# A two-layer diffusion backbone on eight cores: five sample value blocks moved behind the prompt's output projection, two groups instead of one between the samples' taps, and the first MLP block squared by ScalarE

## The edit

Five of the samples' twelve value blocks (5 to 9) leave section B and take the place of the five empty steps between the prompt's output projection and its first MLP block in section C; an attention unit then waits for the value block that it reads and no longer for the last one. In the samples' tap stretch two groups instead of one stand between parts, with fewer groups ahead of it (4 instead of 8) and behind each half (9 instead of 16); six of the groups that were left for after the samples' second pointwise projection (`pw2`) go between its two tiles, and the layer norm of the second tile starts six steps nearer to its last group. The ReLU of the prompt's first MLP block is written to PSUM and squared by ScalarE; VectorE did the product from a copy in SBUF, as it still does for blocks 1 to 3.

```diff
-    main += [("rk", "halo", m) for m in range(2)] + [("v", 1, b) for b in (0, 1, 10, 11, 2, 3, 4, 5, 6, 7, 8, 9)]
+    main += [("rk", "halo", m) for m in range(2)] + [("v", 1, b) for b in (0, 1, 2, 3, 4, 10, 11)]
...
-    main = linear(0, "wo") + [("idle",)] * 5 + b0[0] + b0[1] + b0[2]
+    main = linear(0, "wo") + [("v", 1, b) for b in (5, 6, 7, 8, 9)] + b0[0] + b0[1] + b0[2]
...
-    part, plan, rest = conv_part(1, b1[1] + b1[2] + b1[3], 8, 1, 16, len(main))
+    part, plan, rest = conv_part(1, b1[1] + b1[2] + b1[3], 4, 2, 9, len(main))
     main += part
-    main += linear(1, "pw2")
-    plans += [plan] + [norm((1, "pw2", t), after(main, ("lin", 1, "pw2", 0, t, 7)) + 1 + 6 * t, 1, 1) for t in range(2)]
-    main += rest
+
+    second = linear(1, "pw2")
+    main += second[:8] + rest[:6] + second[8:]
+    plans += [plan] + [norm((1, "pw2", t), after(main, ("lin", 1, "pw2", 0, t, 7)) + 1 + 0 * t, 1, 1) for t in range(2)]
+    main += rest[6:]
...
-    HT_ORDER = [x for x in STEPS if x[0] == "hid" and x[1:3] == (0, 0)]
+    HT_ORDER = [x for x in STEPS if x[0] == "hid" and x[1:3] == (0, 0) and x[3] > 0]
...
     def square_by_dve(step):
         _, s, l, f, t, m = step
-        return s == 0 and l == 0
+        return s == 0 and l == 0 and f > 0
...
                 if s == 0:
                     q.wait_ge(v_set, ("v", 0, 7))
                 else:
-                    q.wait_ge(v_set, ("v", 1, 9))
-                    q.wait_ge(vc_in, "vc")
+                    if blk == "ctx":
+                        q.wait_ge(vc_in, "vc")
+                    else:
+                        q.wait_ge(v_set, ("v", 1, e))
                     q.wait_ge(const_set, "va_ones")
```

## The program it belongs to

```python
def latent_window_attention(q, k, v, k_ctx, v_ctx, sink):   # samples
    ...                     # each block of 128 queries reads 3 key blocks and 256 context keys
    p = jax.nn.softmax(logits, axis=-1).astype(v.dtype)
    o = (jnp.einsum('bnhgqs,bnshd->bnqhgd', p[..., :band], vb)
         + jnp.einsum('bnhgqc,bchd->bnqhgd', p[..., band:band + n_ctx], v_ctx))

def conformer_conv(h, pw1_w, pw1_b, dw_w, dw_b, cn_g, cn_b, pw2_w, pw2_b):
    a, gte = jnp.split(h @ pw1_w + pw1_b, 2, axis=-1)
    u = a * jax.nn.sigmoid(gte)
    u = lax.conv_general_dilated(u, ...) + dw_b              # depthwise, 31 taps
    u = jax.nn.silu(layer_norm(u, cn_g, cn_b))
    return u @ pw2_w + pw2_b

def sq_relu_mlp(h, w1, b1, w2, b2):
    return jnp.square(jax.nn.relu(h @ w1 + b1)) @ w2 + b2

for i in range(DEPTH):      # DEPTH = 2; the same weights for prompt (p) and samples (s)
    ...                     # hp, hs = modulated yp, ys; op, os_ = token mixer (attention or convolution)
    yp = post_norm_update(yp, op, g1p, ln1_g[i], ln1_b[i])   # layer_norm(alpha*x + gate*out)
    ys = post_norm_update(ys, os_, g1s, ln1_g[i], ln1_b[i])
    yp = post_norm_update(yp, sq_relu_mlp(modulate(yp, sh2p, sc2p), *mw), g2p, ln2_g[i], ln2_b[i])
    ys = post_norm_update(ys, sq_relu_mlp(modulate(ys, sh2s, sc2s), *mw), g2s, ln2_g[i], ln2_b[i])
```

## The kernel as it stood

| | |
|---|---|
| time, median of 3 executions | 1622.54 us (1617.74 to 1702.6) |
| profiled execution, its own time | 1617.42 us |
| span in the profile, slowest core (core 7) | 1615.9 us |
| spans of the eight cores | 1604.8 to 1615.9 us |
| TensorE busy with matmuls | 1480.5 us (92%) |
| VectorE busy | 734.3 us (45%) |
| ScalarE busy | 781.2 us (48%) |
| GpSimd busy | 344.8 us (21%) |
| chain that ended last, by engine | TensorE 73%, ScalarE 8%, issue 7%, DMA 5%, VectorE 4%, GpSimd 2% |

### Profiler output for the unedited kernel

The page is one execution under the profiler, slowest core; times in us unless marked ns, Lnnn a source line. Parts: engine busy times, 40 slices in busy tenths (PEclk is TensorE's granted clock), DMA queues, the critical chain, the costliest instruction groups (busy, mean ns, idle before and its releaser), DMA issues.

```text
span 1615.9 us, 32378 instructions; the slowest of 8 cores (1604.8 to 1615.9 us)
## 1 busy us (share of the span) xinstructions
PE 1480.5 (92%) x12068; PEld 740.3 (46%) x12068; DVE 734.3 (45%) x1298; ACT 781.2 (48%) x1281; POOL 344.8 (21%) x431
## 2 busy tenths in 40 slices
PE   1899888999999999999989999999998999999996
PEld 0444432343345446555655455465444444444444
DVE  0245765656655865311333457521142448522217
ACT  0657366645543646134170667524244456852347
POOL 1044821100002543001211045400021116200011
PEclk9999998999999999999999999999999999999998
DMA  9978750178444459454225242435134434554402
GB/s 173 271 173 136 112 81 1 27 130 138 73 113 101 83 91 161 86 88 71 49 36 104 53 79 53 79 55 99 33 63 72 88 69 79 129 106 79 79 1 105
DMA packets 29784, 146.10 MB, mean 90 GB/s; under 512 B 3136, under 2 KB 5696, under 8 KB 15936
## 3 DMA queue, kind: packets, MB, share of 16 engines
q0 software_dynamic: 22896, 121.06, 43.9%
q1 hardware_dynamic: 6736, 22.97, 4.2%
HBM read 250.38 MB, written 10.49 MB: 161 GB/s over the span
## 4 chain that ended last, share of the span: by engine, by line
PE 73%; ACT 8%; issue 7%; DMA 5%; DVE 4%; POOL 2%; ACTq 0%; DVEq 0%; POOLq 0%; SPq 0%
PE ps L687 32%; PE ps L697 22%; PE ps L721 7%; PE ps L743 4%; DMA RING<-W 3%; ACT ps L817 2%; PE ps L711 2%; PE ps L637 2%; PE ps L670 2%; POOL ARENA L1157 1%; PE ps L709 1%; ACT ARENA L793 1%; ACT HS L762 1%; PE ps L618 1%; DMA ARENA<-xT 1%
## 5 line engine op out<-in xcount | busy, mean ns | idle before, releaser
L687 PE MATMUL ps<-ARENA,RING 128*128 128x512 bf16 (+2 forms) x2368 | 475.4, 354 | 4.1 <-DVE ARENA L1041 2.0
L687 PEld LDWEIGHTS ps<-ARENA,RING 128*128 128x128 bf16 x2368 | 226.5, 98 | 224.3 <-issue 24.1
L697 PE MATMUL ps<-HP,RING 128*128 128x512 bf16 x1024 | 237.7, 382 | 7.1 <-issue 2.6
L697 PE MATMUL ps<-HS,RING 128*128 128x352 bf16 (+1 forms) x1280 | 237.1, 342 | 7.3 <-ACT ARENA L819 7.2
L1041 DVE SCALAR_TENSOR_TENSOR ARENA<-ps,COEF,ARENA 128x352 f32<-128x352 f32 (+2 forms) x208 | 130.4, 632 | 213.3 <-PE ps L687 212.9
L817 ACT ACTIVATE ps<-ps,VEC 128x512 f32<-128x512 f32 (+1 forms) x224 | 134.5, 600 | 186.7 <-PE ps L697 184.2
L1126 POOL DMA_DIRECT2D RING<-W x97 | 53.8, 556 | 727.1 <-PE ps L687 290.0
L1041 DVE SCALAR_TENSOR_TENSOR RP<-ps,COEF,RP 128x512 f32<-128x512 f32 x160 | 119.7, 749 | 142.6 <-PE ps L687 142.0
L697 PEld LDWEIGHTS ps<-HS,RING 128*128 128x128 bf16 x1280 | 124.0, 98 | 114.3 <-issue 14.6
L793 ACT ACTIVATE ARENA<-ps 128x1024 bf16<-128x1024 f32 (+1 forms) x132 | 119.7, 907 | 89.3 <-PE ps L637 86.9
L827 ACT ACTIVATE ARENA<-ARENA 128x512 bf16<-128x512 f32 (+2 forms) x120 | 62.6, 541 | 189.4 <-PE ps L711 143.5
(11 more groups left out here) (115 smaller groups left out, 1665.7 us busy)
## 6 DMA issues: line engine op xcount, KB each, us to landing
RING<-W POOLq DMA_DIRECT2D x97, 1024.0 KB, 10.1
RING<-W POOLq DMA_DIRECT2D x56, 256.0 KB, 6.3
ARENA<-xT SPq DMA_DIRECT2D x3, 1408.0 KB, 15.5
ARENA<-xS SPq DMA_DIRECT2D x1, 4224.0 KB, 19.5
yP<-RP SPq DMA_DIRECT2D x8, 512.0 KB, 8.9
RP<-xP SPq DMA_DIRECT2D x1, 2048.0 KB, 18.0
RP<-xP POOLq DMA_DIRECT2D x1, 2048.0 KB, 47.1
ARENA<-xH SPq DMA_DIRECT2D x1, 2048.0 KB, 25.0
```

The source lines that it names most:

```text
L687: i = pe.matmul(ps[:, b, 0:tw], slot[:, kc, m % 4 * 128:(m % 4 + 1) * 128], src[:, kc, c0:c0 + tw], start=kc == 0, stop=kc == 7)
L697: i = pe.matmul(ps[:, b, 0:tw], slot[:, kc, m % 4 * 128:(m % 4 + 1) * 128], H[s][:, kc, a0:a0 + tw], start=kc == 0, stop=kc == 7)
```

## A guess before measuring

TensorE, busy 92% of the span, was taken to set the end nearly everywhere. Taps -6, value blocks -2 and squares -2 us sum to about -10 us, from 1617 to 1622 us to 1610 us, range 1598 to 1624 us.

## Timing with the edit

The kernel needs nearly the same time, 0.3% less.

The changed kernel takes 1617.01 us (median of 20 executions) against 1621.11 us for the kernel before (20 executions): a ratio of 0.997 with a 95% interval of 0.996 to 0.9981, that is 4.9 us less (3.1 to 6.5 us). The forecast was 10 us less. A few executions in which one half of the chip ran at a lower clock are left out of the ratios.

A forecast was written before the change was run, and what follows sets the result against it.

The forecast's parts named there:

- the value blocks' term (-2 us): Section B: five value blocks, 4.7 us in all, leave; -2 us counted, as the output projection may wait; almost free in C.
- its way to the other side: Section C: ScalarE falls behind, 16 groups each wait about half a microsecond more, key-value buffer delays weights; tap stops unchanged: 1630 us.
- the squares (-2 us): Section C: 16 products, 12 us, leave VectorE, which holds TensorE up (4.29 us ahead of one attention step); -2 us.
- the taps (-6 us): Samples' taps: a second group between parts gives instruction supply time; three stops, about 13 us, half counted: -6 us.

## Review

### Why the direction was right and the size was not

The prediction gave 10 us less (2 from the value blocks, 2 from the squares, 6 from the taps); measured were 4.9 us less (ratio 0.997, 0.996 to 0.9981).

**The main cause of the outcome: the taps are all of the gain, since what the moved value blocks gave was taken back by one late transfer.** Section B, up to its query groups, became 8.4 us shorter on the mean of eight cores (44.6 to 36.2 us), and the first half of the prompt's output projection 7.8 us longer (17.2 to 25.0 us). The masks of the samples' attention are loaded at a fixed place in the order of steps, 39.2. With five steps fewer in section B, that place falls behind the section's last step, and GpSimd issues the masks 0.6 us behind a 2 MB read of weights on the same queue. On core 3 they land after 10.3 us instead of 3.4 us; VectorE stands 8.1 us at the mask multiplication, can't accumulate, and TensorE gets no PSUM bank. With the place changed to 37.4, and nothing else, the masks go out ahead of the weights, VectorE waits 0.9 us, the projection takes 17.0 us again, and the kernel 1611.6 us (0.9924, 0.9897 to 0.9951). With the value blocks put back in section B, both the gain and the loss are gone from their stages (44.9 and 17.2 us). So the change with its value blocks in place, but the masks in time, gives 12.3 us.

The Trainium skill ("DMA: Bandwidth & Descriptors", section "Two DMAs through the same engine are not ordered") says that within one queue of a DMA engine the descriptors start in order, though they are pipelined. By that, a small transfer stands in line behind a large one of its own queue; the trace agrees, with the weights landing at 193.4 us and the masks behind them at 194.3 us.

**Step that failed: the value blocks' term (-2 us).** It had two errors. The gain in section B was put at the blocks' own 4.7 us at most; it was 8.4 us. The query groups behind the value blocks take 50.2 us before and 50.5 us after, on every core, although they hold 19 score steps of the prompt's attention instead of 14. GpSimd sets the pace there: of the 52.4 us from its first to its last rotary operation in this stretch it computes for 47.3 us, and the issues of seven weight transfers fill most of the rest; with the masks' transfer issued in it as an eighth it takes 53.2 us. TensorE waited 4.9 us in it before and waits 2.3 us after, so five attention steps that had stood among the value blocks found room there almost for nothing. And what it would cost was looked for in the wrong place: the prediction feared that the last attention unit ends at the output projection (that wait is 1.7 us, against 1.4 us for a rotary buffer before), and, as its way to the other side, that the key-value buffer held longer delays weights. The weights landed ten microseconds before they were read. Five blocks behind the projection were free, as forecast: from its end to the first MLP group 18.5 us after, 18.7 us before.

**Step that failed: the squares (-2 us).** The prediction took 12 us of products from VectorE and counted on shorter waits for it in section C. The squares cost 0.9 us in the first MLP block, and with them goes 1.2 us more in a stretch 600 us later; with the squares back on VectorE both are gone (90.5 us for the block against 91.8, 121.4 us for the stretch against 122.5). The step read "VectorE holds TensorE up by 4.29 us" as "VectorE has too much to do". The wait for VectorE's attention output is 5.3 us on the mean of eight cores in the block before and after, with 12 us of products taken away: that output comes behind a chain of ScalarE's logarithm and exponential. ScalarE got the additional passes, and TensorE's wait for its exponentials rose from 1.6 to 3.5 us. The mechanism of the prediction's other side (ScalarE with squares and exponentials falls behind) was the right one, and small. The 1.2 us further on has another reason: ScalarE stands 0.28 us longer than usual between a ReLU and its square at places that lie a multiple of 128 of its instructions apart, on every core, and 16 more instructions moved one of these pauses to where TensorE waits for the square.

**Step that held: the taps (-6 us).** 6.9 us came off the samples' tap stretch, and 1.2 us went into the first block of the samples' last MLP; this 1.2 us stays (1.0 us) when the taps alone are undone, and it is there with the value blocks or the squares put back as well, so by elimination it belongs to the groups put between the tiles of the second projection and the earlier norm. With one group between the parts, and everything else of the change in place, the stretch takes 8.2 us more and the kernel 1621.1 us. The reason was right as well: TensorE ran out of instructions. Each stop ends 1.2 to 1.6 us behind a packet of 16 KB on the instruction queue; 21 stops in eight cores became 3. The groups behind the stops had run at the lower of TensorE's two clock levels, 1.2 GHz (3.5 us instead of 1.9 us): 54.6 us of half clock on eight cores became 3.4 us. That the number fits is partly luck. The prediction counted 13 us from the three stops of one core and halved them, as some would stay; on the mean of eight cores stops and lower clock were worth 10 us (6.5 and 3.4), and 9 of these 10 us went, not half. The stretch gave 2 us less than that; 1 us of it is found, in longer waits for other engines. That the second group between the parts removes the stops, and not that fewer groups stand ahead of the taps, no run shows by itself.

The Trainium skill ("Runtime: NRT & Kernel Launch", section "Instruction fetch mechanics") says that instructions come in blocks of 16 KiB, 256 instructions, and that the cost of crossing from one block to the next is mostly hidden. The size of the packets agrees; hidden it isn't here: a part of 96 small matmuls, each with its weight load, is 192 instructions in 1.57 us, and the stops behind such parts took 2.5 us on the mean of the kernel before.

**The sum.** By the stages: -8.0 (section B) + 7.8 (masks) + 0.9 and 1.2 (squares) - 6.9 (taps) + 1.2 (order behind them) = -3.8 us, against -3.6 us between the two profiled executions and -4.9 us in the ratio of all. Set against the forecast, the value blocks gave 0.2 us instead of 2, the squares cost 2.1 us instead of giving 2, and the taps with the order behind them gave 5.7 us instead of 6. So by the stages 6 us are missing, 4 from the squares and 2 from the value blocks.

### What to carry to other kernels

When steps are taken out of a stretch, look at everything that was placed by a position in it: a load of 256 KB that slips behind a weight piece on the same queue can cost as much as the move gave. A wait that is named after an engine asks what that engine itself stood at; follow it one step back before you call the engine overloaded, and before you take work off it. Here short matmuls in long runs outpaced the supply of instructions: lay long ones between them, and look for waits with no releaser in the trace.

### What the runs showed of the hardware that had not been expected

A packet of instructions that came late stopped TensorE for 2.5 us on average (52.4 us in 21 stops), and the clock granted behind the stop was often the lower one (54.6 us), so that a stop cost about half as much again as it lasted. Between parts of 1.57 us, one group of 1.90 us left 21 stops of over 1 us on eight cores, two groups of 2.5 us in all (the prompt's taps, the same before and after) 24, and two of 3.63 us in all 3. As an estimate from these lengths, counting matmuls and weight loads, TensorE took in 62, 56 and 44 instructions in a us there; so the supply fell short at 56 and nearly sufficed at 44.

On GpSimd's queue the masks' transfer of 256 KB landed behind the weight piece issued ahead of it, on core 3 in each of three kernels: issued 8.5 us behind the piece it took 3.4 us, 4.5 us behind it 6.2 us, and 0.6 us behind it 10.3 us. It landed 0.8 to 1.8 us after the piece each time.

Between a ReLU and its square, where 0.09 us is usual, ScalarE stood for 0.37 us or a little more at two to four places of its program, the same on every core, that lay a multiple of 128 of its instructions apart. Sixteen more instructions in its program moved one of these pauses into a tight stretch of 121 us, which became 1.2 us longer.
